# Inverse roots by logarithm and exponential, and regrouped norm and Silu stages, in a two-layer hybrid trunk

## The edit

The roots become `exp(-0.5 * ln(v))` on ScalarE, and the reciprocals on VectorE go. The function table that holds both is loaded by name, after a Sigmoid and after the last Silu of a mixer. The stage `roots` is split in two, the conv norm, `convB`, and `retcat` change their places, the second half of the attention sum becomes a stage `osum` and the second `osum` stands ahead of `pre`, and the low part of the first token tile is made after the second root of layer 1's feed-forward norm.

```diff
-          3: [("reto", 0), ("convT", 0)], 4: [("hid", 0), ("cnorm", 0)], 5: [("hid", 1), ("retnorm", 0)],
-          6: [("roots", 0), ("hidT", 0), ("hidT", 1), ("rsilu", 0), ("cnorm", 1), ("retnorm", 1)],
-          7: [("convB", 0), ("cmpkv", 0), ("retcat", 0), ("conv_pw", 0)], 8: [("cscore", 0), ("out", 0)], 9: [("out", 1)],
+          3: [("reto", 0), ("convT", 0)], 4: [("hid", 0), ("cnorm", 0), ("croot", 0)], 5: [("hid", 1), ("cnorm", 1), ("retnorm", 0), ("rroot", 0)],
+          6: [("convB", 0), ("hidT", 0), ("hidT", 1), ("rsilu", 0), ("retnorm", 1)], 7: [("cmpkv", 0), ("conv_pw", 0)],
+          8: [("retcat", 0), ("cscore", 0), ("out", 0)], 9: [("out", 1)],
           10: [("cprobT", 0), ("out", 2), ("cpv", 0), ("cpv", 1)],
-          11: [("out", 3), ("asum", 0), ("asum", 1), ("attn_sum", 0), ("pre", 0)]}
-
-TAIL = [("out_rest", 0), ("attn_sum", 1), ("pre", 1), ("out_rest", 1), ("out_rest", 2), ("xT", 0), ("xT", 1),
-        ("out_rest", 3), ("xT", 2), ("xT", 3)]
+          11: [("out", 3), ("asum", 0), ("asum", 1), ("osum", 0), ("attn_sum", 0)]}
+
+TAIL = [("osum", 1), ("pre", 0), ("out_rest", 0), ("attn_sum", 1), ("pre", 1), ("out_rest", 1), ("out_rest", 2), ("xT", 0),
+        ("xT", 1), ("out_rest", 3), ("xT", 2), ("xT", 3)]
...
+LOG_EXP = "natural_log_exp_and_others"
...
             def root(n, i):
+                logs = NT * n + i + 2 * (n > 0) + 2 * (n > 2)
 
                 act.wait_ge(s_ms, NT * n + i + 1)
                 act.wait_ge(s_ss, square_at(n, i, 1) + 1)
-                A(stat[:, 0, i:i + 1], stat[:, 1, i:i + 1], ACT.Sqrt, bias=stat[:, 2, i:i + 1], scale=1.0 / D)\
-                    .then_inc(s_root, 1)
+                A(stat[:, 0, i:i + 1], stat[:, 1, i:i + 1], ACT.Ln, bias=stat[:, 2, i:i + 1], scale=1.0 / D)\
+                    .then_inc(s_log, 1)
+                act.wait_ge(s_log, logs + 1)
+                A(stat[:, 3, i:i + 1], stat[:, 0, i:i + 1], ACT.Exp, scale=-0.5).then_inc(s_root, 1)
+
+            def inverse_root(o, var, logs):
+
+                A(var, var, ACT.Ln).then_inc(s_log, 1)
+                act.wait_ge(s_log, logs + 1)
+                return A(o, var, ACT.Exp, scale=-0.5)
...
                         A(gates[:], gates[:], ACT.Sigmoid).then_inc(s_gates, 1)
+                        act.preload_act_table_set(LOG_EXP)
...
                         A(rgate[:], rgate[:], ACT.Silu).then_inc(s_rsilu, 1)
+                        act.preload_act_table_set(LOG_EXP)
...
-                    elif stage == "roots":
+                    elif stage == "croot":
                         act.wait_ge(s_cvar, l + 1)
-                        A(clst[:, 3, :], clst[:, 2, :], ACT.Sqrt).then_inc(s_croot, 1)
+                        inverse_root(clst[:, 4, :], clst[:, 2, :], NT + l * (2 + 2 * NT)).then_inc(s_croot, 1)
+                    elif stage == "rroot":
                         act.wait_ge(s_rvar, l + 1)
-                        A(rst[:, 3, :, :], rst[:, 2, :, :], ACT.Sqrt).then_inc(s_rroot, 1)
+                        inverse_root(rst[:, 4, :, :], rst[:, 2, :, :], NT + l * (2 + 2 * NT) + 1).then_inc(s_rroot, 1)
...
                         if k == 0:
                             full(act, l, "score", len(UNITS) - 1)
-                            act.preload_act_table(ACT.Sqrt)
...
                 for i in range(NT):
                     root(1, i)
-                for i in range(NT):
-                    act.wait_ge(s_rstd, i + 1)
+                act.preload_act_table(ACT.Silu)
+                act.wait_ge(s_root, NT * 2)
...
                         dve.wait_ge(s_rroot, l + 1)
-                        link(V.reciprocal(st[:, 4, :], st[:, 3, :]))
                         link(V.tensor_tensor(r3, r3, spread(st[:, 4, :], 2, HD), ALU.mult))
...
                         dve.wait_ge(s_croot, l + 1)
-                        link(V.reciprocal(clst[:, 4, :], clst[:, 3, :]))
                         V.tensor_tensor(cln[:], cln[:], spread(clst[:, 4, :], 2, CONV_CH), ALU.mult)\
...
-                    elif stage == "attn_sum":
+                    elif stage == "osum":
                         for u in (7, 8, 10, 11) if k else (6, 9):
                             freed(dve, l, "pv", u)
                         V.tensor_tensor(obr[:, 0, k, :, :], obr[:, 0, k, :, :], obr[:, 1, k, :, :], ALU.add)\
...
-            def rstd(n, i):
+            def rooted(n, i):
 
                 dve.wait_ge(s_root, NT * n + i + 1)
-                return V.reciprocal(stat[:, 3, i:i + 1], stat[:, 0, i:i + 1])
...
                         elif h:
-                            rstd(3, i).then_inc(s_rstd, 1)
-                            dve.wait_ge(s_rstd, NT + i + 1)
-                            if i == 0:
+                            rooted(3, i)
+                            if i:
                                 token_low(0)
```

More of the change, by code:

```diff
@@ L370, in hybrid_trunk_kernel @@
         s_ms = sem("s_ms")
+        s_log = sem("s_log")
         s_root = sem("s_root")
@@ L401, in hybrid_trunk_kernel @@
         s_ysum = sem("s_ysum")
-        s_rstd = sem("s_rstd")
         s_dense = sem("s_dense")
@@ L1187, in mixer @@
                         if h:
-                            act.wait_ge(s_rstd, NT + i + 1)
+                            act.wait_ge(s_root, NT * 3 + i + 1)
                             A(xh[:, i, :], x[:, i, :], ACT.Copy, scale=stat[:, 3, i:i + 1]).then_inc(s_xh, 1)
@@ L1377, in mean_square @@
                     .then_inc(s_ms, 1)
-            def rstd(n, i):
+            def rooted(n, i):
                 dve.wait_ge(s_root, NT * n + i + 1)
-                return V.reciprocal(stat[:, 3, i:i + 1], stat[:, 0, i:i + 1])
             def normed(n, i):
-                link(rstd(n, i))
+                rooted(n, i)
                 V.tensor_scalar(xn[:, i, :], x[:, i, :], stat[:, 3, i:i + 1], None, ALU.mult).then_inc(s_xn, 1)
@@ L1665, in dense @@
                     mean_square(1, i)
-                for i in range(NT):
-                    rstd(1, i).then_inc(s_rstd, 1)
-                dve.wait_ge(s_rstd, NT)
+                rooted(1, NT - 1)
                 for J in range(STEPS):
@@ L1824, in final_norm @@
                         mean_square(4, i)
-                    link(rstd(4, i))
+                    rooted(4, i)
                     for h in range(2):
```

## What the kernel has to compute

```python
for l in range(2):
    h = rmsnorm(x, ln_attn[l])
    x = x + concat([nsa(h), conformer_conv(h), retention(h)]) @ w_out[l]
    h = rmsnorm(x, ln_ffn[l])
    x = x + (swiglu(h) if l == 0 else moe_ffn(h))
return rmsnorm(x, ln_final)

rmsnorm:   x * rsqrt(mean(x*x) + 1e-6) * g
conv:      silu((h - mu) * rsqrt(var + 1e-5) * ln_g + ln_b) @ conv_pw
retention: silu(gate) * ((o - mu) * rsqrt(var + 1e-5)) * gn_g
```

## Baseline

| | before |
|---|---|
| time, median of 3 runs | 1354.37 us (1353.11 to 1355.37) |
| profiled execution: its time, its span | 1353.87 us, 1352.0 us |
| TensorE busy | 1302.2 us (96%) |
| VectorE busy | 983.9 us (73%) |
| ScalarE busy | 830.1 us (61%) |
| chain that ended last | PE 86%, DVE 9%, ACT 3%, issue 1%, DMA 1% |

### Its profile

One profiled execution on the slowest core, in us unless ns is written; L12 is line 12 of the kernel. 1 busy time (PEld: TensorE's weight loads), 2 busy tenths in 40 slices (PEclk: granted clock), 3 DMA queues, 4 the chain that ended last, 5 costly groups with the idle time before them and its releaser, 6 DMA issues.

```text
span 1352.0 us, 15838 instructions
## 1 busy us (share of the span) xinstructions
PE 1302.2 (96%) x6137; PEld 1044.3 (77%) x6137; DVE 983.9 (73%) x1117; ACT 830.1 (61%) x1195; POOL 4.1 (0%) x11
## 2 busy tenths in 40 slices
PE   8997999999999978999999999999999999999997
PEld 6866568888888654788888888888888888888885
DVE  2475355555425843699998999898999898999996
ACT  1125354444411353588877878887888877888785
POOL 0000000000000000000000000000000000000000
PEclk9998999999999989899999999999999999999999
DMA  8206066552520440799988989988999988999891
GB/s 327 110 25 279 23 285 252 189 188 69 232 96 0 166 160 1 294 382 373 372 341 339 367 335 379 372 349 316 366 363 374 365 348 324 357 366 374 322 358 44
DMA packets 32912, 357.63 MB, mean 265 GB/s; under 512 B 3777, under 2 KB 3905, under 8 KB 5313
## 3 DMA queue, kind: packets, MB, share of 16 engines
q1 hardware_dynamic: 32832, 356.56, 67.5%
HBM read 355.49 MB, written 1.05 MB: 264 GB/s over the span
## 4 chain that ended last, share of the span: by engine, by line
PE 86%; DVE 9%; ACT 3%; issue 1%; DMA 1%; SPq 0%; DVEq 0%; ACTq 0%
PE ps L566 82%; DVE wlU L1635 3%; PE ps L569 3%; DVE x L1766 2%; DMA ring<-mix_in 1%; ACT whU L1204 1%; DVE wlD L1642 0%; DVE arena L1471 0%; DVE x L1605 0%; DVE arena L1653 0%; ACT gTh L1230 0%; ACT L1174 0%; ACT L1130 0%; ACT L1151 0%; ACT xn L1061 0%
## 5 line engine op out<-in xcount | busy, mean ns | idle before, releaser
L1635 DVE TENSOR_TENSOR wlU<-ring,whU 128x2048 fp32r<-128x2048 f32 x198 | 453.1, 2288 | 72.4 <-ACT whU L1204 69.0
L1204 ACT ACTIVATE whU<-ring 128x1024 fp32r<-128x1024 f32 x396 | 418.7, 1061 | 65.1 <-PE ps L566 61.0
L566 PE MATMUL ps<-whU,hTh 128*128 128x512 f32 x880 | 353.0, 401 | 5.0 <-DVE wlU L1635 5.0
L566 PE MATMUL ps<-whU,hTl 128*128 128x512 f32 x880 | 344.9, 392 | 0.0
L566 PE MATMUL ps<-wlU,hTh 128*128 128x512 f32 x880 | 343.0, 390 | 0.0
L1642 DVE TENSOR_TENSOR wlD<-ring,whD 128x2048 fp32r<-128x2048 f32 x97 | 222.0, 2289 | 51.7 <-ACT whD L1216 51.7
L1216 ACT ACTIVATE whD<-ring 128x1024 fp32r<-128x1024 f32 x194 | 205.3, 1066 | 75.0 <-PE ps L566 69.6
L566 PEld LDWEIGHTS ps<-whU,hTh 128*128 128x128 f32 x880 | 165.3, 188 | 38.9 <-DVE wlU L1635 7.5
L566 PEld LDWEIGHTS ps<-whU,hTl 128*128 128x128 f32 x880 | 165.1, 188 | 36.0
L566 PEld LDWEIGHTS ps<-wlU,hTh 128*128 128x128 f32 x880 | 166.1, 189 | 32.2
L566 PE MATMUL ps<-whD,gTh 128*128 128x512 f32 x428 | 168.1, 393 | 0.4 <-DVE gTl L1660 0.4
(11 more groups left out here) (196 smaller groups left out, 993.5 us busy)
## 6 DMA issues: line engine op xcount, KB each, us to landing
ring<-moe_in SPq DMA_DIRECT2D x88, 2048.0 KB, 7.9
ring<-moe_in SPq DMA_DIRECT2D x88, 1024.0 KB, 8.0
ring<-ffn_in SPq DMA_DIRECT2D x11, 2048.0 KB, 7.6
ring<-mix_in SPq DMA_DIRECT2D x6, 3072.0 KB, 10.3
ring<-ffn_in SPq DMA_DIRECT2D x11, 1024.0 KB, 7.2
ring<-mix_in SPq DMA_DIRECT2D x4, 2048.0 KB, 13.0
ring<-mix_in SPq DMA_DIRECT2D x2, 2176.0 KB, 8.2
ring<-mix_in SPq DMA_DIRECT2D x2, 2112.0 KB, 13.6
```

The costliest lines, as they stand in the source:

```text
L566: return nc.tensor.matmul(o, lhsT, rhs, start=first, stop=last, skip_group_check=True)
L1204: A(whU[:, p, :], ring[:, f.slot(J), p * PIECE:(p + 1) * PIECE], ACT.Copy).then_inc(s_hi, 1)
L1635: V.tensor_tensor(wlU[:, w, :], raw, whU[:, w, :].bitcast(F32), ALU.subtract).then_inc(s_lo, 1)
```

## A guess before measuring

The prediction took TensorE, 96% busy, as the bound: 12 us from the mixers' middles, 5 and 6 from their ends, 1 from the tokens' low part, 24 in all, less one for new waits, gave 1331 us, range 1324 to 1341.

## Timing with the edit

Faster: a run takes 2.3% less time than it did.

| | before | after |
|---|---|---|
| time, median of 4 runs each | 1353.98 us (1353.11 to 1355.37) | 1323.42 us (1322.95 to 1323.81) |
| span of the profiled execution | 1352.0 us | 1321.3 us |
| TensorE busy | 1302.2 us | 1292.4 us |
| loads of a function table on ScalarE | 22 | 13 |

The ratio after to before is 0.9773, with a 95% interval of 0.9756 to 0.979. The kernel is 30.6 us faster where 23 were forecast, and it ends just under the range.

A forecast was written before the change was run, and what follows sets the result against it.

The forecast's parts named there:

- The idle time in the middle of the mixers: Middle of each mixer: TensorE waits 1.86, 1.80 and 4.37 us, 8.03 in all; about 2.5 would come back.
- The idle time at the ends: End of each mixer: second attention sum waits behind VectorE's weight split; holes of 3.83 and 4.88 us should close.
- The work at half clock: Behind closed holes: retention transposes, 1.09 us, nearer full clock; about 1 us of slow matmuls gained at each mixer's end.
- One microsecond for new waits: Whole kernel: one us taken off the 24 us sum for new waits between stages.
- The low part of the token tile: Layer 1: the tokens' low part, 1.28 us, leaves the path to the last `x` addition; 1 us gained.
- The new roots: Five norms: logarithm and exponential cost about the same as square root and reciprocal; stages behind just start earlier.
- The strongest way to slower: If logarithm and exponential shared no table: 14 roots pay two loads each, 36 us, ending near 1366 us.

## Review

### Why the prediction was right in its direction and wrong in its size

The main cause of the measured 30.6 us is what the prediction named: TensorE, which takes its stages in order, waits less in the middle and at the end of both mixers. Its idle time fell by 20.7 us, and the forecast had 20.8 us of idle time in it. The step that failed is the size of another term, the slow matmuls behind those waits. It was put at 3 us, and the same matmul work took 10.3 us less. That is why the time left the forecast range. Of the 10.3 us, 7.4 lie in the stretches whose waits were closed and 2.9 at the router, where the prediction had nothing.

- **The idle time in the middle of the mixers** was forecast as 8.03 us in each, of which 2.5 would come back. It was 8.4 us, with a wait of 0.35 us ahead of the compressed keys that the forecast left out, and 3.1 and 2.6 came back. Of this, 2.15 us in each came where it was looked for: the transposed probabilities stand behind the retention root on ScalarE (0.50 us), and the compressed keys behind a Silu that follows the table load (1.65 us). Waits of 0.82 and 0.47 us ahead of the first output product were not foreseen. That the net idle time fits to 0.1 us is in part luck. The new order is what closed these waits: with the norm stages alone put back, and the table named again behind the Silu, the wait ahead of `conv_pw` was 4.36 us as before, and the kernel took 1337.73 us, 14.3 more.
- **The idle time at the ends**, 3.83 and 4.88 us, went entirely, as forecast. With the second attention sum alone put back behind the weight split the kernel took 1333.48 us, 10.1 more. Of that 5.85 us was idle.
- **The work at half clock is the step that failed.** The prediction gave it 0.5 us in the middle of each mixer and 1 us at each end, 3 us in all, and nothing at the router. The traces show 10.3: 2.3 and 1.3 us in the middles, 1.9 us at each end, and 2.9 us at the router and the first gather. In the middle of layer 0 the largest part is `conv_pw`, which the prediction gave no gain: 3.57 us before, at a granted clock of 0.52, and 1.95 us after at 1.00. In layer 1 it stays slow, 3.75 us before and 3.54 us after at 0.53, so the change closes its long wait there and still leaves it near half clock. At the ends the clock is shown to be the cause by a run of the kernel before with 68 matmuls of zeros in three of its holes and all waits as they were. It took 1349.68 us instead of 1354.12, and the sixteen matmuls of the output product behind a hole fell from 8.61 and 8.26 us to 7.03, the time that they have in the changed kernel. In the middles it is read from the granted clock alone.
- **One microsecond for new waits** was taken off the sum of 24. The new waits are in the 3.1 and 2.6 us above, so it was not needed.
- **The low part of the token tile**, 1 us: the hole ahead of the last transposes of `x` did shrink from 1.51 to 0.51 us, but not for the reason given. With that work alone put back in its old place the hole is 0.44 us, and with the new roots and every stage in its old place it is 0.44 us too. So the new roots closed it. Before, ScalarE waits 1.48 us for a reciprocal on VectorE there.
- **The new roots** were called neutral at the five norms. At the feed-forward norm of layer 1 they are not, by the microsecond just told; at the other four the work behind moves by some 0.2 us at most. They also take away the load of the square root's table, 1.28 us, ahead of the weight split and shorten the conv norm's wait. Alone, with all orders as before, they take the kernel to 1344.64 us, 9.6 us less. Undone in the changed kernel, one at a time, the regrouping of the norm stages is worth 14.3 us and the earlier attention sum 10.1 us. The three make 34.0 us, 3.4 more than the whole, so they overlap: the sixteen matmuls of layer 0 took 8.73 us with the attention sum alone put back, and 7.03 us with the norm stages put back as well.
- **The strongest way to slower**, table loads between logarithm and exponential, did not come about in the changed kernel, but it is real. With the norm stages in the old order a Silu stands behind the named load; the trace then has eight more loads at four roots, and the kernel is 10.2 us slower than with the table named once more. The Trainium skill, "ScalarE: Activation LUTs", section "Table sets: the hidden batching unit", says that the set `natural_log_exp_and_others` holds both functions and so needs one load and not two. The changed kernel agrees, with no load at any root; the run in the old order shows that it holds only while this set is the one loaded.

The granted clock in these rows is 1.00 or 0.50, that is 2.4 or 1.2 GHz, with values between where a stretch has both. The Trainium skill, "TensorE: Matmul & The Clock Gate", section "What's actually happening", describes it as a gate that passes half or all pulses by how busy the engine has been. The zeros in the holes at the ends agree: being busy with them was enough for a granted clock of 1.00 behind. The router's matmuls in the same run do not show it so plainly: TensorE was busy for all of their last 2.90 us and was granted 0.51.

What stays open is the router. Its 32 matmuls took 5.80 us before, 3.64 us in the changed kernel and in the one with the low part put back, and 4.3 to 6.3 us in five others. The clock falls somewhere in them or just behind them, and what sets the moment was not isolated. The wait right ahead does not decide it: it is 0.51 us in the changed kernel, and 0.51 us in the one with the norm stages in the old order and the table named again, where they took 4.96 us; with that wait of the kernel before filled with zeros they took 5.00. In the changed kernel the router was worth 2.2 us, 2.9 with the first gather, and no run shows that the closed waits earned it.

### What to carry to other kernels

A hole in TensorE's work costs its own length, and the work behind it may run at half clock: price that work too, by comparing its duration with the same shape at a granted clock of 1.00, and don't take a duration that stands behind a hole for normal. Before a function is replaced to save a table load, look at what stands between it and the load that it relies on; one Silu in between, in each mixer, brought eight loads back. When parts of a change are undone one at a time, look in the trace for what else came with the undoing, and undo them together too: the parts of this change make 34.0 us one by one and 30.6 together.

### What the runs showed of the hardware

- Behind a hole of 2.40 us the sixteen matmuls ran at full clock in one kernel (7.03 us) and partly at half clock in another (8.73 us). A hole of this length is not safe and not always dear.
- In one execution of the changed kernel `conv_pw` comes a microsecond of work after a hole of 1.65 us in both layers. It took 1.95 us at a granted clock of 1.00 in layer 0, and 3.54 us at 0.53 in layer 1.
- The clock fell with no hole right ahead: in the kernel before with zeros in three of its holes the last long wait, 1.74 us, had ended some 16 us earlier, yet TensorE was busy for all of the last 2.90 us of the router's work, matmuls that are 8 columns wide, and was granted 0.51.
- Behind the waits of 0.68 and 1.74 us that were left after the zeros the sixteen matmuls ran at 1.00.
